# Splitting streamed weights on GpSimd in four pieces of 256 columns

### What is the reference?

```python
def squared_relu_mlp(x, w_up, w_down):
    return jnp.square(jax.nn.relu(x @ w_up)) @ w_down
...
proj = jnp.einsum('bsd,de->bse', h, w_in)
...
x = x + jax.nn.sigmoid(x @ ple_w_gate[i] + ple_b_gate[i]) * (p[i] @ ple_w_proj[i])
```

### What was edited?

Each of the two instructions that split a block is issued as four over 256 columns each. The last of the four signals, as the single one did. The one-element addition ahead of them stays.

```diff
+W_PIECES = [slice(c * D // 4, (c + 1) * D // 4) for c in range(4)]
...
                 pool.tensor_tensor(HOLD[:, 1 + s:2 + s], HOLD[:, 0:1], HOLD[:, 0:1], ALU.add)
-                pool.tensor_scalar(W_hi[:, s, :], W_raw[:, r, :], 1.0, 1.0, ALU.mult, ALU.mult).then_inc(w_hi, 1)
+                for c in W_PIECES:
+                    done = pool.tensor_scalar(W_hi[:, s, c], W_raw[:, r, c], 1.0, 1.0, ALU.mult, ALU.mult)
+                done.then_inc(w_hi, 1)
                 pool.wait_ge(w_hi, n + 1)
-                pool.tensor_tensor(W_lo[:, s, :], W_raw[:, r, :], W_hi[:, s, :].bitcast(F32),
-                                   ALU.subtract).then_inc(w_lo, 1)
+                for c in W_PIECES:
+                    done = pool.tensor_tensor(W_lo[:, s, c], W_raw[:, r, c], W_hi[:, s, c].bitcast(F32), ALU.subtract)
+                done.then_inc(w_lo, 1)
```

### What does the profiler show before the change?

How to read it: one execution, slowest core, us unless ns; L and a number is a source line. 1 busy time by engine, 2 the same in 40 slices (tenths; PEclk the granted TensorE clock), 3 DMA queues, 4 the chain that set the end, 5 groups by cost and what they waited for, 6 DMA issues and landing times.

```text
span 1489.2 us, 19731 instructions
## 1 busy us (share of the span) xinstructions
PE 1475.4 (99%) x7141; PEld 1198.9 (81%) x7150; DVE 707.4 (48%) x868; ACT 434.9 (29%) x880; POOL 901.6 (61%) x719
## 2 busy tenths in 40 slices
PE   9999999999999999999999999999999999999999
PEld 6888677878878888888888888877888888888887
DVE  6674658260036676103541183677777300552253
ACT  3242665141123422001210053766152100221032
POOL 7766035486633597667776656810659666777653
PEclk9999999999999999999999999999999999999999
DMA  6323011232221333333233322310323333333322
GB/s 207 113 86 107 16 43 62 80 113 84 89 69 43 99 99 110 93 94 98 99 99 99 95 65 96 123 35 15 99 68 116 99 99 94 93 97 99 99 85 85
DMA packets 37891, 132.72 MB, mean 89 GB/s; under 512 B 4368, under 2 KB 4800, under 8 KB 37824
## 3 DMA queue, kind: packets, MB, share of 16 engines
q1 hardware_dynamic: 37296, 130.39, 27.6%
q10 hardware_dynamic: 528, 1.36, 0.3%
HBM read 129.59 MB, written 2.10 MB: 88 GB/s over the span
## 4 chain that ended last, share of the span: by engine, by line
PE 94%; DVE 2%; ACT 2%; DMA 1%; POOL 0%; issue 0%; DVEq 0%; SPq 0%; ACTq 0%; POOLq 0%
PE PS L644 22%; PE PS L645 22%; PE PS L646 22%; PE PS L595 3%; PE PS L596 3%; PE PS L577 3%; PE PS L822 2%; PE PS L669 1%; PE PS L670 1%; PE PS L671 1%; PE PS L1099 1%; PE PS L914 1%; PE PS L929 1%; DMA W_raw<-in_weights 1%; PE PS L784 1%; PE PS L786 1%
## 5 line engine op out<-in xcount | busy, mean ns | idle before, releaser
L536 POOL TENSOR_TENSOR W_lo<-W_raw,W_hi 128x1024 fp32r<-128x1024 f32 x238 | 601.0, 2525 | 19.9
L533 POOL TENSOR_TENSOR HOLD<-HOLD 1x1 f32<-1x1 f32 x238 | 61.9, 260 | 550.9 <-PE PS L646 307.2
L644 PE MATMUL PS<-A_hi,W_hi 128*128 128x512 f32 x904 | 352.6, 390 | 0.0
L645 PE MATMUL PS<-A_hi,W_lo 128*128 128x512 f32 x904 | 351.9, 389 | 0.0
L646 PE MATMUL PS<-A_lo,W_hi 128*128 128x512 f32 x904 | 351.9, 389 | 0.0
L534 POOL TENSOR_SCALAR W_hi<-W_raw 128x1024 fp32r<-128x1024 f32 x238 | 247.3, 1039 | 0.0
L644 PE MATMUL PS<-H_hi,W_hi 128*128 128x512 f32 x512 | 199.2, 389 | 0.0
L645 PE MATMUL PS<-H_hi,W_lo 128*128 128x512 f32 x512 | 199.2, 389 | 0.0
L646 PE MATMUL PS<-H_lo,W_hi 128*128 128x512 f32 x512 | 199.2, 389 | 0.0
L644 PEld LDWEIGHTS PS<-A_hi,W_hi 128*128 128x128 f32 x904 | 170.0, 188 | 35.8 <-DVE A_lo L1733 0.5
L646 PEld LDWEIGHTS PS<-A_lo,W_hi 128*128 128x128 f32 x904 | 169.8, 188 | 35.4
(11 more groups left out here) (347 smaller groups left out, 2037.2 us busy)
## 6 DMA issues: line engine op xcount, KB each, us to landing
W_raw<-in_weights SPq DMA_DIRECT2D x238, 512.0 KB, 3.5
X<-in_x SPq DMA_DIRECT2D x8, 256.0 KB, 5.9
out<-X SPq DMA_DIRECT2D x7, 256.0 KB, 4.1
RELU<-in_ple_in ACTq DMA_DIRECT2D x2, 512.0 KB, 3.7
CONST<-in_constants SPq DMA_DIRECT2D x1, 849.5 KB, 8.8
PARAM<-in_params SPq DMA_DIRECT2D x1, 320.5 KB, 7.3
SIN<-in_positions ACTq DMA_DIRECT2D x1, 256.0 KB, 4.0
out<-X SPq DMA_DIRECT2D x2, 128.0 KB, 1.7
```

The costliest lines, as they stand in the source:

```text
L533: pool.tensor_tensor(HOLD[:, 1 + s:2 + s], HOLD[:, 0:1], HOLD[:, 0:1], ALU.add)
L536: pool.tensor_tensor(W_lo[:, s, :], W_raw[:, r, :], W_hi[:, s, :].bitcast(F32), ALU.subtract).then_inc(w_lo, 1)
L644: pe.matmul(PS[:, bank, :], W_hi[:, slot, w], hi[:, kk, :], start=first, stop=False)
L645: pe.matmul(PS[:, bank, :], W_lo[:, slot, w], hi[:, kk, :], start=False, stop=False)
```

### What were the times without the change?

| | |
|---|---|
| median of 3 runs | 1488.28 us (1486.82 to 1488.86) |
| the profiled execution | 1491.34 us, span 1489.2 us |
| TensorE matmul busy | 1475.4 us, 99% |
| VectorE busy | 707.4 us, 48% |
| ScalarE busy | 434.9 us, 29% |
| GpSimd busy | 901.6 us, 61%, 719 instructions |
| W_hi, 238 instructions | 247.3 us, mean 1039 ns |
| W_lo, 238 instructions | 601.0 us, mean 2525 ns |
| a block on GpSimd, start to start, where it waits for TensorE's slot (at 605 us) | 5.44 us, 1.7 us of it idle |
| the same where it splits without a pause beside VectorE (at 545 us) | 4.41 us |
| chain that ended last | PE 94%, DVE 2%, ACT 2%, DMA 1% |

### What was predicted before the run?

The prediction took TensorE to bound the kernel. Minus 2.2 us (gate-row wait), minus 1.6 (lower clock) and plus 1 to 2 (start) made together about minus 2 us: 1486.6 us, range 1483 to 1491.

### Did it help?

New time over old: 1.0097, so slower.

The changed kernel takes 1503.65 us (1503.02 to 1504.71) beside 1488.57 us for the kernel before: 1.0097 of it, 95% interval 1.0083 to 1.0111, or 15.1 us slower. The profiled execution took 1504.71 us with a span of 1502.9 us.

What follows compares the result with a forecast made beforehand.

Steps and rivals of the forecast that it cites:

- It still keeps up at about 5, though with less room: GpSimd's splits: about 5 us a block with the added instructions, against about 5.4 for TensorE, so GpSimd keeps up.
- TensorE's total wait of 0.3 us for W_lo: TensorE's waits for the split weights: 0.3 us in sum, one in the whole run, so no long waits there.
- The cost of an added instruction: GpSimd's six more instructions for each block: at most 0.15 us each, 0.5 to 0.9 us a block.
- The strongest way to a slower time: After phase starts: added instructions cost 0.3 us or more, GpSimd beside VectorE falls behind 5.4 us a block; about 1495 us.
- Turns with VectorE: GpSimd and VectorE appear to alternate by whole instructions; quarter pieces should cut VectorE's waits to well under 1 us.
- Minus 2.2 and minus 1.6 us at the gate rows: TensorE's wait for VectorE's gate rows (PARTS_B) goes, minus 2.2 us; the lower clock after it goes, minus 1.6 us.
- Plus 1 to 2 us at the start: At the third block, W_lo already ends last and two splits stand in series with its load: plus 1 to 2 us.

### Why was the prediction wrong?

**The main cause.** The change makes GpSimd late once, where two phases with woven tiles stand close together, and TensorE then loses 9 of the 15 us (9.8 us in the trace: 6.7 in two waits for W_lo and the rest at the lower clock behind them). Whole instructions for the eight of the 238 blocks that are split there brought 1503.65 down to 1494.59 us; pieces for those eight alone brought 1488.19 up to 1497.37. With whole instructions for 48 blocks, those eight, the start and the first tiles of the two MLPs, the time was 1487.94 us beside 1487.38 for the kernel before, a difference within the noise. So the other 6 us lie mainly at the start and where the two MLPs begin: there the changed kernel's trace loses 1.7, 2.8 and 1.8 us, and the trace with 48 whole blocks loses nothing.

**"It still keeps up at about 5, though with less room": the step that failed.** The prediction compared GpSimd's time for a block with TensorE's, and so put nothing into its sum for W_lo coming late after the start. The rates were roughly right: 5.29 us a block beside VectorE (forecast about 5), against 5.44 for TensorE. But a rate that keeps up does not rebuild a lead at once. Woven tiles hold three blocks and release them together, and the next woven tiles want three at once. Between the gate phase's woven tiles and those of the rope phase GpSimd must do seven splits while TensorE does five blocks and four products more, 28.1 us. At 4.04 us a split on average, the splits took 28.28 us before and just sufficed; at 5.05 us they took 35.34, and TensorE waited 6.7 us and then ran at half its clock for a few us more. The forecast took TensorE's total wait of 0.3 us for W_lo as a sign of room; it was no measure of it. The lead at the tightest place was, and it was nil.

**The cost of an added instruction: right.** At most 0.15 us was forecast; 0.15 was measured. Six of them a block, times seven, is about 6.2 of the 7.06 us by which the seven splits grew. With six more one-element additions in each of those eight blocks and no pieces, the kernel took 1497.04 us, the same within the noise as with pieces: the starts alone make this loss.

**The strongest way to a slower time: right in kind.** It had GpSimd falling behind after the starts of phases, at a price of 0.3 us an instruction and a rate below TensorE's. It came about at half that price, because the lead was too short, not the rate.

**Turns with VectorE: right.** The prediction had the two engines take turns by whole instructions, so that shorter ones would let VectorE in sooner. SQR fell from 1272 to 918 ns and H_lo from 1915 to 1028 ns on average. That fits what the Trainium skill states in "SBUF — State Buffer", section "Who interferes with whom": an operation of VectorE with two SBUF inputs contends with a GpSimd operation that reads SBUF, and the port pair that they share is an exclusive lock. The price was W_lo in pieces at 3.60 us beside VectorE against 2.83 alone.

**Minus 2.2 and minus 1.6 us at the gate rows: there in the trace, hardly in the median.** The forecast counted a wait of TensorE for VectorE's gate rows and the lower clock behind it. The changed kernel's TensorE gained 4.0 us there on the profiled execution of before, but that one had taken 1491.34 us, 3 us over its median. Two things shrink the gain. The longer splits of the same blocks cost 0.7 to 0.8 us just ahead of the gate rows. And one trace with the same wait of 2.2 us had no lower clock behind it, so the 1.6 us are not paid in every execution; against that trace, pieces at the gate rows alone gain 1.5 us net. With pieces there alone the median fell by 0.7 us, and the interval, -2.4 to +0.6, includes 1.5 and no difference. How much of the wait the median holds stays open.

**Plus 1 to 2 us at the start: the size was right, the place was not.** The forecast saw the loss at the third block. TensorE lost 1.7 us, but on the first block: its W_lo took 4.63 us instead of 2.37, while VectorE worked beside the pieces, and TensorE waited 2.5 us for it. The forecast's terms add up to -1.8 to -2.8 us; its 1486.6 us lies 1.7 below the median of 1488.28.

### What carries over to other kernels?

Before a helper engine is made slower, look for the place where its lead is shortest, not at its rate or at the consumer's total wait. Between two bursts of demand, count how many items the producer must deliver and how long the consumer's work in between lasts. Here that count, seven splits against five blocks, stood at 28.3 against 28.1 us in the trace before, and 0.9 us more for each split would have told of the loss. Shorter instructions on one of two engines that take turns helped the other here, and cost the first a start each, 0.15 us; they can pay only where the other engine is waited for, and even there the gain could not be told from the noise. And a gain read from one profiled execution should be set beside that execution's distance from the median.

### What did the runs show that was not expected?

- A wait of a few microseconds on TensorE can cost about half as much again in clock: after idle gaps of 2.48 and 4.25 us close together the grant was 0.50 of full for several microseconds, and about 3 us passed beyond the 6.7 of the gaps. After a gap of 2.0 to 2.2 us at the gate rows the grant fell in three traces (0.68, 0.69 and 0.66 over the 5 us behind it) and not in a fourth.
- 190 of 238 blocks with six added GpSimd instructions each, in the trace 214 us more of GpSimd's time on W_hi and W_lo, cost nothing that could be measured.
- VectorE's tiny operations wait for GpSimd like its large ones: one over 128 x 4 elements took 0.66 us beside W_lo pieces and 0.16 with GpSimd idle, and one over 4 x 512 took 2.57 us beside whole instructions and 0.96 beside pieces.
- The kernel before varies by 5.5 us from one execution to the next (1486.81 to 1492.29 us), the changed one by 1.7 (1503.02 to 1504.71, four runs) and the one with 48 whole blocks by 0.9.
